# A delta rule's triangular inverse as two 64x64 blocks per tile and head, with bank, scaling and eviction orders changed

**Profiler page.** One profiled execution on the slowest core, in us unless ns is written; L12 is line 12 of the kernel. 1 busy time (PEld: TensorE's weight loads), 2 busy tenths in 40 slices (PEclk: granted clock), 3 DMA queues, 4 the chain that ended last, 5 costly groups with the idle time before them and its releaser, 6 DMA issues.

```text
span 2488.6 us, 37872 instructions
## 1 busy us (share of the span) xinstructions
PE 2316.2 (93%) x13936; PEld 1998.7 (80%) x13937; DVE 1564.6 (63%) x1916; ACT 1147.3 (46%) x1495; POOL 247.6 (10%) x152
## 2 busy tenths in 40 slices
PE   8999999999998998997998989998998999989894
PEld 6778646888887777645988989998998989889893
DVE  3586565444442586564886664444786768878886
ACT  3423233222213423233775553434675567777674
POOL 3544100000003544101000000000000000000001
PEclk9989999999999999998999999999999999999997
DMA  5315593222203212004897774555897778989896
GB/s 183 92 36 209 178 324 141 101 101 101 84 0 119 90 38 85 35 1 170 330 360 248 265 269 153 188 199 197 298 349 274 276 275 327 358 306 352 315 350 224
DMA packets 89931, 497.75 MB, mean 200 GB/s; under 512 B 9024, under 2 KB 9296, under 8 KB 56944
## 3 DMA queue, kind: packets, MB, share of 16 engines
q1 hardware_dynamic: 85632, 481.48, 53.7%
q0 software_dynamic: 2304, 8.39, 0.9%
q10 hardware_dynamic: 1920, 6.82, 0.8%
HBM read 480.13 MB, written 51.45 MB: 214 GB/s over the span
## 4 chain that ended last, share of the span: by engine, by line
issue 53%; PE 36%; DVE 6%; POOL 2%; ACT 2%; DMA 1%; POOLq 0%; DVEq 0%; SPq 0%; ACTq 0%
PE ps L704 7%; PE ps L706 7%; PE ps L705 7%; PE ps L1052 4%; PE ps L920 3%; PE ps L903 2%; PE ps L1011 1%; DVE MIX L1832 1%; PE ps L690 1%; POOL M L1750 1%; DMA X<-in_x 1%; DVE M L2133 0%; PE ps L1028 0%; PE ps L878 0%; POOL X L1754 0%
## 5 line engine op out<-in xcount | busy, mean ns | idle before, releaser
L2192 DVE TENSOR_TENSOR GUR<-REG,GUR 128x2048 fp32r<-128x2048 f32 x246 | 560.2, 2290 | 169.6 <-ACT GUR L1604 153.3
L1604 ACT ACTIVATE GUR<-REG 128x2048 fp32r<-128x2048 f32 x224 | 428.2, 1915 | 109.9 <-PE ps L1185 77.9
L1171 PE MATMUL ps<-M,REG 128*128 128x144 f32 (+2 forms) x2688 | 375.6, 303 | 28.6 <-issue 28.6
L1171 PEld LDWEIGHTS ps<-M,REG 128*128 128x128 f32 x2688 | 372.6, 193 | 29.6 <-issue 29.6
L1639 ACT ACTIVATE REG<-ps 128x208 f32<-128x208 f32 x224 | 76.9, 343 | 331.8 <-PE ps L1171 195.7
L1203 PE MATMUL ps<-GUR,HTL 128*128 128x256 f32 x1680 | 217.0, 290 | 12.5 <-DVE GUR L2192 12.5
L1203 PEld LDWEIGHTS ps<-GUR,HTL 128*128 128x128 f32 x1680 | 211.9, 197 | 13.2 <-issue 13.2
L1220 PE MATMUL ps<-GUR,HTL 128*128 128x512 f32 x840 | 205.9, 400 | 0.0
L2192 DVE TENSOR_TENSOR DR<-REG,DR 128x2048 fp32r<-128x2048 f32 x67 | 153.5, 2291 | 58.6 <-ACT DR L1604 58.6
L1185 PE MATMUL ps<-M,REG 128*128 128x144 f32 (+2 forms) x1344 | 186.0, 299 | 0.0
L1185 PEld LDWEIGHTS ps<-M,REG 128*128 128x128 f32 x1344 | 183.7, 190 | 0.0
(11 more groups left out here) (322 smaller groups left out, 3668.3 us busy)
## 6 DMA issues: line engine op xcount, KB each, us to landing
REG<-in_moe_gu SPq DMA_DIRECT2D x225, 1024.0 KB, 4.8
REG<-in_moe_d SPq DMA_DIRECT2D x112, 1024.0 KB, 6.5
REG<-in_w_in SPq DMA_DIRECT2D x50, 512.0 KB, 3.9
REG<-in_ffn_gu SPq DMA_DIRECT2D x22, 1024.0 KB, 5.2
moe_in<-in_zeros SPq DMA_DIRECT2D x25, 832.0 KB, 23.7
moe_out<-in_zeros SPq DMA_DIRECT2D x16, 832.0 KB, 55.6
REG<-in_ffn_d SPq DMA_DIRECT2D x11, 1024.0 KB, 5.0
REG<-in_w_out SPq DMA_DIRECT2D x4, 2048.0 KB, 10.3
```

The lines of the kernel that those rows point to most:

```text
L1171: ins = mm(ps[j][:, 256 * s:256 * s + width], w[:, s, k, :], xet[:, k, 0:width], start=(k == 0), stop=(k == KD - 1))
L1604: fn(dst[:, 0, :], src, ACT.Copy).then_inc(sem("w_high"), 1)
L2192: return v.tensor_tensor(dst, src, high.bitcast(F32), ALU.subtract)
```

**Timings so far.**

| what | value |
| --- | --- |
| median of 3 runs | 2485.88 us (2484.87 to 2489.39) |
| the profiled execution | 2490.5 us, its span 2488.6 us |
| TensorE busy | 2316.2 us, 93% of the span |
| VectorE busy | 1564.6 us, 63% |
| ScalarE busy | 1147.3 us, 46% |
| GpSimd busy | 247.6 us, 10% |
| chain that ended last, by engine | issue 53%, PE 36%, DVE 6% |
| of it the inverse's products | L920 3%, L903 2% |
| inverse in layer 0 | from 206.6 us to 273 us of the span |
| granted TensorE clock, mean | 0.965 of full speed |

**Reference program.**

```python
gamma = jnp.exp(jnp.where(causal, G[..., :, None] - G[..., None, :], -jnp.inf))
kb = kc * bc
a_kk = jnp.where(strict, jnp.einsum('bhnid,bhnjd->bhnij', kb, kc) * gamma, 0.0)
rhs = jnp.concatenate([vc * bc, kb * jnp.exp(G)[..., None]], axis=-1)
sol = lax.linalg.triangular_solve(a_kk, rhs, left_side=True, lower=True, unit_diagonal=True)
u, w = sol[..., :GDN_DV], sol[..., GDN_DV:]
a_qk = jnp.einsum('bhnid,bhnjd->bhnij', qc, kc) * gamma

def step(state, xs):
    u_, w_, qg_, aqk_, kd_, dl_ = xs
    v_new = u_ - jnp.einsum('bhck,bhkv->bhcv', w_, state)
    o = jnp.einsum('bhck,bhkv->bhcv', qg_, state) + jnp.einsum('bhij,bhjv->bhiv', aqk_, v_new)
    state = dl_[..., None, None] * state + jnp.einsum('bhck,bhcv->bhkv', kd_, v_new)
    return state, o
```

**Patch.** Only the diagonal blocks are kept, each 64x64: a tile's two blocks stand one above the other in the 128 partitions, the four heads in 256 columns. A group of four 128x128x128 products becomes eight of 64x64x64, each on its half of the partitions. The starting `TT` moves from GpSimd to VectorE, the score evictions of `kk` are split by halves of the partitions, the dense FFN's bank rotation starts where the previous stage left off, three of four tiles are scaled for the FFN norm ahead of the last residual additions, and in the projection the GLA scan and the delta rule's decay rows come earlier on VectorE.

```diff
--- before.py
+++ after.py
@@ -48,7 +48,7 @@
 NBANK = 8
 
 
-CONSTS = [("ident", 128), ("onesblk", 128), ("causal", 128), ("neg", 128), ("levels", 6 * 128), ("blk_a", 256),
+CONSTS = [("ident", 128), ("onesblk", 128), ("causal", 128), ("neg", 128), ("levels", 6 * 64), ("ident_c", 64), ("blk_a", 256),
           ("blk_d", 256), ("scanmask", 512), ("before", 128), ("ones", 128), ("iota", 256), ("sel", 4 * 128),
           ("selp", 2 * 128), ("idx", 32)]
 COFF = {}
@@ -103,7 +103,8 @@
     for n in range(LEVELS):
         s = 1 << n
         lv.append(((r // (2 * s)) == (q // (2 * s))) & (r % (2 * s) < s) & (q % (2 * s) >= s))
-    put("levels", np.concatenate(lv, 1))
+    put("levels", np.concatenate([m[:, 0:CH] | m[:, CH:P] for m in lv], 1))
+    put("ident_c", (r % CH) == q[:, 0:CH])
     w = np.arange(256)[None, :]
     put("blk_a", (r // HD) == (w % P) // HD)
     put("blk_d", (r // 32) == w // HD)
@@ -160,11 +161,11 @@
                 self.next += 1
             self.take(k)
 
-    def loop(self, keys, outer=None):
+    def loop(self, keys, first):
 
         per, place = [0] * NBANK, {}
         for i, k in enumerate(keys):
-            b = i % NBANK
+            b = (first + i) % NBANK
             per[b] += 1
             place[k] = (b, per[b])
         return place, per
@@ -243,6 +244,7 @@
         return v.rearrange("p (n w) -> p n w", n=n) if n > 1 else v
 
     ident = C("ident")
+    ident_c = C("ident_c")
 
     TMP = 0
     qd, kd = m(6656, 1), m(7168, 1)
@@ -279,7 +281,7 @@
     gam = X[:, 0:2, :].rearrange("p a (b w) -> p (a b) w", w=512)
     Tm = gam
     TT = X[:, 2:4, :].rearrange("p a (b w) -> p (a b) w", w=512)
-    AT = HT[:, 0:4, :]
+    AT = HT[:, 0:4, 0:NT * CH].rearrange("p h (t w) -> p h t w", t=NT)
     AQ = HT[:, 4:8, :]
     gp = [slot0[:, 0, :], slot0[:, 1, :]]
     e3 = [slot0[:, 2, :], slot0[:, 3, :]]
@@ -369,8 +371,6 @@
 
 
     bk = Banks()
-    ffn_place, ffn_per = bk.loop([(g, w) for g in range(2)
-                                  for w in ["g0", "u0", "g1", "u1"] + [f"y{i}" for i in range(8)]])
     ffn_base = None
     for l in range(L):
         bk.take(*[("nT", l, "m", d) for d in range(KD)])
@@ -423,10 +423,13 @@
         bk.take(*[("wo", l, i, n) for i in range(NT) for n in range(2)])
         bk.take(*[("nT", l, "f", d) for d in range(KD)])
         if l == 0:
+            ffn_first = bk.next % NBANK
+            ffn_place, ffn_per = bk.loop([(g, w) for g in range(2)
+                                          for w in ["g0", "u0", "g1", "u1"] + [f"y{i}" for i in range(8)]], ffn_first)
             ffn_base = list(bk.count)
             ffn_trips = FT // 4
             bk.count = [c + ffn_trips * n for c, n in zip(bk.count, ffn_per)]
-            bk.next = 0
+            bk.next = ffn_first
             bk.take(*[("f", w) for w in ["g0", "u0", "g1", "u1"] + [f"y{i}" for i in range(8)]])
         else:
             bk.take(("lgT",), ("lg",), ("rk",))
@@ -864,6 +867,15 @@
             for p in range(2):
                 u = use(("bb", l, p))
                 done(mm(claim(pe, u)[:], selp[0:4, p, :], BG[0:4, :], start=True, stop=True), u)
+
+        def blocks(bank, t, stat, mov):
+
+            for h in range(H):
+                for c in range(2):
+                    r = slice(CH * c, CH * c + CH)
+                    w = slice(CH * h, CH * h + CH)
+                    ins = mm(bank[r, w], stat[r, w], mov[r] if mov is ident_c else mov[r, w], start=True, stop=True)
+            return ins
 
         def gdn(l):
             pe.wait_ge(sem("kq_n"), of_layer(l, "kq_n", 4))
@@ -897,11 +909,7 @@
                         evacuated(pe, use(("q", l, n - 1, t)))
                         evacuated(pe, use(("qt", l, n - 1, t)))
                     u = use(("p", l, n, t))
-                    bank = claim(pe, u)
-                    for h in range(H):
-                        c = slice(h * P, (h + 1) * P)
-                        ins = mm(bank[:, c], LT[t % 2][:, c], ident if n == 0 else Tm[:, t, c], start=True, stop=True)
-                    done(ins, u)
+                    done(blocks(claim(pe, u), t, LT[t % 2], ident_c if n == 0 else Tm[:, t, :]), u)
                     if n and t:
                         solve_q(l, n, t - 1)
                 if n:
@@ -913,12 +921,8 @@
                 if w == "q" and n == LEVELS - 1:
                     continue
                 u = use((w, l, n, t))
-                bank = claim(pe, u)
-                for h in range(H):
-                    c = slice(h * P, (h + 1) * P)
-                    lhs, rhs = (TT[:, t, c], Ps[t % 2][:, c]) if w == "q" else (Ps[t % 2][:, c], TT[:, t, c])
-                    ins = mm(bank[:, c], lhs, rhs, start=True, stop=True)
-                done(ins, u)
+                lhs, rhs = (TT[:, t, :], Ps[t % 2]) if w == "q" else (Ps[t % 2], TT[:, t, :])
+                done(blocks(claim(pe, u), t, lhs, rhs), u)
 
         def gdn_scan(l):
             for w in ("kbg", "kd", "vb"):
@@ -926,22 +930,25 @@
                     evacuated(pe, use(("tr", l, w, p)))
             for t in range(NT):
                 evacuated(pe, use(("qt", l, LEVELS - 1, t)))
-            for p in range(2):
-                u = use(("w", l, p))
-                bank = claim(pe, u)
-                for h in (2 * p, 2 * p + 1):
+            for c in range(2):
+                u = use(("w", l, c))
+                bank = claim(pe, u)[:].rearrange("p (a t w) -> p a t w", a=2, t=NT)
+                r = slice(CH * c, CH * c + CH)
+                for h in range(H):
                     o = HD * (h % 2)
                     for i in range(NT):
-                        ins = mm(bank[o:o + HD, i * P:(i + 1) * P], tok_kbg[:, i, HD * h:HD * h + HD],
-                                 TT[:, i, h * P:(h + 1) * P], start=True, stop=True)
+                        ins = mm(bank[o:o + HD, h // 2, i, :], tok_kbg[r, i, HD * h:HD * h + HD],
+                                 TT[r, i, CH * h:CH * h + CH], start=True, stop=True)
                 done(ins, u)
             for k in range(2):
                 u = use(("u", l, k))
                 bank = claim(pe, u)
                 for i in range(2):
                     for h in range(H):
-                        ins = mm(bank[:, 256 * i + HD * h:256 * i + HD * h + HD], TT[:, 2 * k + i, h * P:(h + 1) * P],
-                                 tok_vb[:, 2 * k + i, HD * h:HD * h + HD], start=True, stop=True)
+                        for c in range(2):
+                            r = slice(CH * c, CH * c + CH)
+                            ins = mm(bank[r, 256 * i + HD * h:256 * i + HD * h + HD], TT[r, 2 * k + i, CH * h:CH * h + CH],
+                                     tok_vb[r, 2 * k + i, HD * h:HD * h + HD], start=True, stop=True)
                 done(ins, u)
             evacuated(pe, use(("w", l, 0)))
             evacuated(pe, use(("w", l, 1)))
@@ -1514,12 +1521,13 @@
                         pn, pt_ = (n, t - 2) if t > 1 else (n - 1, t + 2)
                         filled(act, use(("qt", l, pn, pt_)))
                     u = use(("p", l, n, t))
-                    free(fn(Ps[t % 2], filled(act, u)[:], ACT.Copy), u)
+                    free(fn(Ps[t % 2][:, 0:H * CH], filled(act, u)[:, 0:H * CH], ACT.Copy), u)
 
         def gdn_scan(l):
             for p in range(2):
                 u = use(("w", l, p))
-                free(fn(wT[:, p, :], filled(act, u)[:], ACT.Copy), u)
+                free(fn(wT.rearrange("p a (t c w) -> p a t c w", t=NT, c=2)[:, :, :, p, :],
+                        filled(act, u)[:].rearrange("p (a t w) -> p a t w", a=2, t=NT), ACT.Copy), u)
             for k in range(2):
                 u = use(("u", l, k))
                 free(fn(uu[:, 2 * k:2 * k + 2, :], filled(act, u)[:].rearrange("p (t c) -> p t c", t=2), ACT.Copy), u)
@@ -1715,7 +1723,6 @@
     @block.gpsimd
     def _(pool):
         lv = C("levels").rearrange("p (n w) -> p n w", n=LEVELS)
-        idb = ident[:, None, :].to_broadcast([P, H, P])
         for l in range(L):
             if l:
 
@@ -1746,13 +1753,9 @@
                         filled(pool, use(("p", l, pn, pt_)))
                         if n == 0 or (n == 1 and t < 2):
                             pool.wait_ge(sem("tt0"), of_layer(l, "tt0", k - 1))
-                    lt = LT[t % 2].rearrange("p (h w) -> p h w", h=H)
-                    nc.gpsimd.tensor_tensor(lt, AT[:, :, t * P:(t + 1) * P],
-                                            lv[:, n, None, :].to_broadcast([P, H, P]), ALU.mult).then_inc(sem("mask_lt"), 1)
-                    if n == 0:
-                        pool.wait_ge(sem("mask_lt"), of_layer(l, "mask_lt", k + 1))
-                        nc.gpsimd.tensor_tensor(TT[:, t, :].rearrange("p (h w) -> p h w", h=H), idb, lt,
-                                                ALU.subtract).then_inc(sem("tt0"), 1)
+                    lt = LT[t % 2][:, 0:H * CH].rearrange("p (h w) -> p h w", h=H)
+                    nc.gpsimd.tensor_tensor(lt, AT[:, :, t, :],
```

(46 more changed lines are left out.)

**Predicted.** TensorE was taken to bound the kernel where the change acts. Levels 43, level 0 7, VectorE work -4, early scaling 4 and the small reorderings 2 sum to 52 us: 2434 us, range 2412 to 2470.

**Effect.** New time over old: 0.9749, so faster.

The changed kernel takes 2421.52 us (median of four runs, 2417.99 to 2430.05) against 2485.59 us before: ratio 0.9749, 95% interval 0.9729 to 0.9768, 64 us less. The profiled execution of the changed kernel took 2417.99 us, its span is 2415.9 us.

A forecast was written before the change was run, and what follows sets the result against it.

The forecast's parts named there:

- copies underneath: Inverse from level 1 on: evictions of some 0.4 us each, 3.3 us a level, fit under about 6 us of TensorE.
- The sum of the levels: Five inverse levels in each of two layers: 6.5 us a level with hand-overs, 10 x 4.3 = 43 us won.
- VectorE's other work: Inside level 1: about 6 us of VectorE work on head group d now shows partly, 2 us back per layer.
- Level 0: First mask to level 1: halved masks and start on VectorE win 8 us, less about 1 us for split evictions.
- The early scaling: Ahead of the last residual: scaling three of four tiles there saves 2 us per layer.
- the terms of 4 and 2 us: Early scaling, 2 us per layer; reordered scan, products for u and w and FFN banks, 1 or 2 us together.
- The pairs don't overlap: Inverse levels keep their length, some 10 us of gain are left: 2476 us; no chance of its own given.
- The slower case with 1.27 us a group: Inverse: no overlap, records never under 79 ns, 4.4 us more per level, 2520 us; slower by over 0.2% had 0.06.
- A granted clock that falls in a less filled array: TensorE in the split products: would also push towards slower; no size or chance of its own given.

**Why the prediction was right.**

The forecast was 2434 us, 52 us less than before, in a range of 2412 to 2470 us; measured were 2421.5 us, 64 us less.

**The main cause.** The forecast said that the two 64x64 blocks of a head would be multiplied at the same time, and the kernel gained because they are: two 64x64x64 products on different parts of TensorE's array overlap. Measured in a kernel that does nothing else, a group of eight such products takes 0.475 us when they alternate between the halves of the partitions, 0.942 us when all eight sit on one quarter, and 0.904 us as the four 128-wide products of before. By these costs the levels (twelve groups each) would have become slightly longer without the overlap, 11.3 us against 10.84 us. With the same products in another order, four on one half and then four on the other, about 14 us of the gain were lost. In the kernel the levels 1 to 5 of the inverse fell from 54.0 to 38.0 us in layer 0 and from 54.7 to 31.7 us in layer 1, 39 of the 64 us.

**What limits the inverse.** The forecast had TensorE alone on the path, with copies underneath. That held but for one copy of 0.39 us that stands on the chain in each level: with the copies made 512 columns wide again a level took 6.15 us against 5.89 us. The group was put at 0.45 to 0.5 us and measured 0.475 us; the level was put at 6.5 us and levels of twelve groups without a pause or a low clock measured 5.9 to 6.3 us.

**The sum of the levels was right by luck: its errors cancel.** Forecast were 43 us less, minus 4 us for VectorE's other work that would now show in level 1, 39 us; measured were 39 us. But the 4 us did not come. Level 1 became 4.3 and 4.6 us shorter in the two layers, as much as the forecast gave to every level; in a run where VectorE was busy for 7.3 of the 8.8 us of layer 1's level 1, with that work inside it, the level was no longer than in the changed kernel (9.1 us). Level 1 did stay slow, 8.5 and 9.1 us where the later ones take 6. Its granted clock was 0.74 and 0.69 of full speed, so part of it ran at 1.2 GHz; but before the change it was slow too, 12.8 and 13.7 us at 0.85 and 0.79, against 10.84 us for a later level. What came in place of the 4 us is two pauses of TensorE in layer 0, 4.3 us in all, that the forecast did not have, with a low clock behind them: level 2 took 12.5 us there, where a later level takes 6.1 us. With nine bulk transfers of zeros moved from layer 0's inverse to layer 1's, the pauses moved with them: none in layer 0, where the levels then took 31.3 us in place of 38.0 us, and 6.5 us in layer 1, where they took 40.2 us in place of 31.7 us. Five levels without a pause saved 4.5 to 4.95 us each, a little more than the 4.3 us forecast. The last level saved 3.9 us in each layer: the forecast counted it like the others, but it has eight groups and not twelve.

**Level 0 was over-sized.** The forecast gave 7 us for halved masks and for the start matrix moved to VectorE; the stretch from the score products to level 1 gave 3.7 us in both layers together. The missing part is a wait that used to be hidden: GpSimd blanks a corner of the attention bias before level 1's masks and for that waits for the bias transfer, 2.6 us in layer 0's chain. With that step moved one level later the stretch shrank by another 2.9 and 2.5 us. The kernel's time did not change by it (2421.9 us): layer 0 lost most of it to longer pauses, and behind layer 1's inverse 4.5 us went at a granted clock of 0.91 in place of 1.00. Level 1 then ran at a clock of 1.00 in layer 0 and of 0.71 in layer 1, so that wait alone does not set the clock; what does stays open.

**The side changes were under-sized, and this is the larger miss.** These are the order of VectorE's work in the projection, the early scaling and the FFN's first bank. The early scaling of three tiles was given 4 us, and the reordered projection, the products for `w` and `u` and the FFN banks 1 or 2 us together. With all side changes undone and the inverse kept, the kernel took 2441.4 us, against 2421.5 us; by the ratios to the kernel before on the same chip, 0.9811 and 0.9749, they are worth about 15 us (7 to 24 us by the intervals), and the stages of the trace show 12.9 us of that. The products for `w` and `u` gave another 3.4 us. Almost all of it is `u`, whose products now alternate between the halves (3.73 us before, 1.88 us after); `w`, which changes the column half only after every fourth product, took 2.54 us before and 2.48 us after. So the terms of 4 and 2 us were too small, and the forecast gave no row for either. TensorE's one wait on VectorE that the reordering takes away was 1.7 us in the kernel before and 3.8 us with the side changes undone; the products behind it started 3.6 us later than in the changed kernel. The stretch from the scan to the FFN, where the early scaling lies, was 3.7 us longer. Which of the three changes is worth what was not measured one by one.

**The forecast's ways out.** "The pairs don't overlap" (2476 us) is ruled out by 0.475 against 0.942 us. The slower case with 1.27 us a group did not come: even on one quarter a group takes 0.942 us. A granted clock that falls in a less filled array did not show: 22 us of products on one quarter ran at 1.00, and the first level had a low clock before the change as well.

The Trainium skill, "TensorE: Matmul & The Clock Gate", Part 3, says that weight loads overlap with products in flight only when the row group differs. Here the measurement decides otherwise: with operands always on partitions 0 to 63 and only the results alternating, a group with its loads took the same 0.475 us, and the loads were busy for 11.3 of the 11.4 us of that stretch.

**What to carry to other kernels.**

A block-diagonal product is worth splitting only if neighbouring instructions land on different parts of TensorE's array: alternate the row or column half with every product, since the loop order alone moved a group from 0.475 to 0.591 us, and without any alternation the split cost 4% more than the whole product. When a stage is made twice as fast, look for what it used to hide: here a GpSimd wait for a transfer ahead of it, 2.6 us in layer 0, and pauses of TensorE beside bulk transfers, without which layer 0's levels took 6.7 us less. But the time of the whole kernel changed by neither (2421.9 and 2424.5 us against 2421.5 us): what was won in one stage went in another. Small reorderings around the main change are worth a run of their own: here they were put at up to 6 us and gave about 15.

**What the hardware showed that was not expected.**

Overlap does not need strict alternation. With four products on one half and then four on the other a group still took 0.591 us, between 0.475 and 0.942 us.

Alternating only the rows of the array (in two banks) or only its columns gave the same 11.41 us for 24 groups as alternating both.

Two products from different row groups wrote different halves of the partitions of one PSUM bank without loss: 11.41 us, as much as with two banks. The Trainium skill says in "TensorEngine Tiling (Array Packing)", Gotcha 1, that different row tiles cannot access the same bank at once; for opposite halves of the partitions the measurement shows no such cost.

TensorE paused for 3.05 and 1.27 us in the middle of a group, with all data there, while nine transfers of 832 KB kept the DMA engines full; the pauses left when the transfers left, and came to the other layer with them (1.64 and 4.83 us). That these are late loads of its instructions fits the fixed distance of 124 matmul records and the DMA queue of kind "instruction": in each of thirteen pauses in six kernels a 16 KB packet of it landed 1.0 to 1.6 us before TensorE went on. It stays an inference, as no row says what a packet holds.

Behind the longer pauses the granted clock was low. In the changed kernel, over the level with the two pauses it was 0.86, and over the 5.6 us between them 0.70, against 1.00 where the same level had no pause.
